# Order of the gather halves and the hid transposes in the expert loop of a two-block transformer kernel

**Profiler page.** One profiled execution on the slowest core, in us unless ns is written; L12 is line 12 of the kernel. 1 busy time (PEld: TensorE's weight loads), 2 busy tenths in 40 slices (PEclk: granted clock), 3 DMA queues, 4 the chain that ended last, 5 costly groups with the idle time before them and its releaser, 6 DMA issues.

```text
span 2086.5 us, 23576 instructions
## 1 busy us (share of the span) xinstructions
PE 2021.3 (97%) x9700; PEld 1277.4 (61%) x9700; DVE 660.6 (32%) x1253; ACT 441.0 (21%) x888; POOL 291.9 (14%) x260
## 2 busy tenths in 40 slices
PE   8999999999999999999999999989999999899998
PEld 6764444434446664344443447878788768787886
DVE  2331111111112341111111115498610155985112
ACT  2311011101012311010101104444210144433101
POOL 1300000000000300000000006770000277500002
PEclk9999999999999999999999999999999999999999
DMA  9346999999996347999999993453234545431351
GB/s 352 121 172 276 428 429 428 429 428 429 428 363 217 121 182 313 428 428 428 428 429 428 429 389 101 156 195 112 68 121 164 202 141 192 159 125 55 124 203 59
DMA packets 112983, 557.16 MB, mean 267 GB/s; under 512 B 4784, under 2 KB 32976, under 8 KB 87824
## 3 DMA queue, kind: packets, MB, share of 16 engines
q1 hardware_dynamic: 111344, 551.51, 66.4%
q10 hardware_dynamic: 1440, 4.36, 0.6%
q0 software_dynamic: 128, 0.30, 0.1%
HBM read 555.10 MB, written 1.05 MB: 267 GB/s over the span
## 4 chain that ended last, share of the span: by engine, by line
PE 85%; DVE 10%; ACT 2%; issue 2%; DMA 1%; POOL 0%; SPq 0%; POOLq 0%; DVEq 0%; ACTq 0%
PE bank L1566 18%; PE bank L1778 11%; PE bank L1806 11%; PE bank L1780 11%; PE bank L1574 6%; PE bank L1752 6%; PE bank L1558 3%; DVE work L1353 3%; PE bank L1925 3%; PE bank L1635 3%; PE bank L1871 2%; PE bank L1869 2%; PE bank L1870 2%; DVE work L1405 2%; DVE work L1349 1%
## 5 line engine op out<-in xcount | busy, mean ns | idle before, releaser
L1566 PE MATMUL bank<-hT,ring 128*128 128x256 f32 x1504 | 339.5, 383 | 0.0
L655 POOL TENSOR_TENSOR w_lo<-ring,w_hi 128x512 fp32r<-128x512 f32 (+1 forms) x176 | 235.3, 1359 | 543.5 <-ACT w_hi L828 540.8
L1566 PEld LDWEIGHTS bank<-hT,ring 128*128 128x128 f32 x1504 | 286.6, 192 | 38.9 <-issue 0.7
L1778 PE MATMUL bank<-ring,work 128*64 128x512 f32 x512 | 224.5, 594 | 0.0
L1780 PE MATMUL bank<-ring,work 128*64 128x512 f32 x512 | 224.4, 594 | 0.0
L1275 DVE TENSOR_TENSOR work<-work,bank 64x512 f32<-64x512 f32 x64 | 67.3, 1051 | 411.7 <-ACT work L791 411.7
L613 POOL TENSOR_TENSOR stat<-stat,power 128x1 f32<-128x1 f32 (+1 forms) x18 | 10.8, 600 | 1104.0 <-DVE stat L952 1068.9
L791 ACT ACTIVATE work<-bank 64x512 f32<-64x512 f32 x64 | 37.8, 591 | 544.4 <-PE bank L1780 544.4
L1574 PEld LDWEIGHTS bank<-work,h 128*128 128x128 f32 x1088 | 128.5, 192 | 19.8 <-issue 18.0
L1566 PE MATMUL bank<-work,ring 128*128 128x256 f32 x608 | 136.9, 378 | 0.0
L1574 PE MATMUL bank<-work,h 128*128 128x128 f32 x1088 | 133.2, 276 | 1.5 <-DVE small L1233 1.5
(11 more groups left out here) (269 smaller groups left out, 2628.7 us busy)
## 6 DMA issues: line engine op xcount, KB each, us to landing
ring<-w_in_dram SPq DMA_DIRECT2D x38, 2048.0 KB, 9.1
ring<-w_gate_dram SPq DMA_DIRECT2D x32, 2048.0 KB, 12.6
ring<-w_up_dram SPq DMA_DIRECT2D x32, 2048.0 KB, 16.9
ring<-w_down_dram SPq DMA_DIRECT2D x32, 2048.0 KB, 18.4
ring_tail<-w_down_dram SPq DMA_DIRECT2D x16, 2048.0 KB, 19.0
work<-w_gate_dram SPq DMA_DIRECT2D x16, 2048.0 KB, 13.7
work<-w_up_dram SPq DMA_DIRECT2D x16, 2048.0 KB, 18.7
ring_tail<-w_gate_dram SPq DMA_DIRECT2D x16, 2048.0 KB, 14.0
```

The lines of the kernel that those rows point to most:

```text
L655: pool.tensor_tensor(w_lo[:, g % CHUNKS, 0:n], w[:, k], w_hi[:, g % CHUNKS, 0:n], ALU.subtract).then_inc(chunk_lo, 1)
L1566: mm = pe.matmul(dst, w[:, k, f * P:(f + 1) * P], rhs[:, k], start=(k == 0), stop=(k == nk - 1))
L1778: pe.matmul(m_bank(m)[gate, :], lhs, wg[:, k], start=(k == 0), stop=(k == KD - 1), skip_group_check=True)
```

**Starting point.**

| what | value |
|---|---|
| time, median of 3 | 2088.0 us (2087.59 to 2088.24) |
| profiled execution, its own time | 2088.24 us |
| span in the profile | 2086.5 us |
| granted TensorE clock, mean | 0.993 |
| TensorE matmul busy | 2021.3 us (97%) |
| ScalarE / VectorE busy | 441.0 us (21%) / 660.6 us (32%) |
| chain that ended last | PE 85%, DVE 10%, ACT 2%, issue 2%, DMA 1% |
| gather, line 1574 | 1088 matmuls: 32 in each of 32 pairs and 32 ahead of each layer's loop |
| data rate in 30 us stretches of the expert loop (280 to 580 us) | 428 to 429 GB/s, granted clock 1.00 in each |

**Reference program.**

```python
def hierarchical_moe(h, w_rg, b_rg, w_re, b_re, w_gate, w_up, w_down):
    ...
    x_slots = xf[slot_tok].reshape(n_blocks, MOE_BLOCK, d)

    def expert_block(args):
        xb, e = args
        return (jax.nn.silu(xb @ w_gate[e]) * (xb @ w_up[e])) @ w_down[e]

    y_slots = lax.map(expert_block, (x_slots, block_expert)).reshape(cap, d)
    y_assign = y_slots[dest] * g_sorted[:, None].astype(h.dtype)
    y = jax.ops.segment_sum(y_assign, tok_sorted, num_segments=t)
```

**Change tried.** In each pair, TensorE's two gather halves now stand together ahead of the transposes of hid; before, the transposes stood between the two halves. The programs of the other engines are unchanged. ScalarE still copies the gather's first half, then hidT, then the output; VectorE still copies the gather's second half ahead of its half of the output.

```diff
                         if p == 3:
                             pe.wait_ge(M["picked"], i + 2)
-                        m_claim(m0 + T_NEXT)
-                        m_done(gather(m_bank(m0 + T_NEXT), 0, (p + 1) % 4), m0 + T_NEXT)
+                        for half in range(2):
+                            m = m0 + T_NEXT + half
+                            m_claim(m)
+                            m_done(gather(m_bank(m), half, (p + 1) % 4), m)
                         m = m0 + T_HID
                         m_claim(m)
                         m_emptied(m0 + T_GU)
...
                         for f in range(FE):
                             mm = pe.transpose(m_bank(m)[:, f * P:(f + 1) * P], hid[:, b, f * P:(f + 1) * P], ident[:])
                         m_done(mm, m)
-                        m_claim(m0 + T_NEXT + 1)
-                        m_done(gather(m_bank(m0 + T_NEXT + 1), 1, (p + 1) % 4), m0 + T_NEXT + 1)
                         m_claim(m0 + T_OUT)
                         m_claim(m0 + T_OUT + 1)
                         wd = [weights_in(p, 4), weights_in(p, 5)]
```

**Estimate beforehand.** The prediction took TensorE to bound the expert loop, with the weight stream close behind. 32 waits of 0.95 us less 8 gains of 0.15 us gave 29.2 us; 2088.0 + 29.2 = 2117.2 us, predicted as 2117, range 2111 to 2124.

**Effect.**

| what | before | after |
|---|---|---|
| time, median | 2088.12 us (2087.59 to 2089.38) | 2111.2 us (2108.85 to 2112.57) |
| profiled execution, its own time | 2088.24 us | 2113.88 us |
| span in the profile | 2086.5 us | 2112.1 us |
| TensorE matmul busy | 2021.3 us | 2025.6 us |
| one turn of the expert loop | 115.77 us | 118.66 us |

What follows compares the result with a forecast made beforehand.

Steps and rivals of the forecast that it cites:

- Which engine sets the pace: In the expert loop TensorE sets the pace at 115.77 us a turn; no row shows it waiting for a weight.
- the stream gained room: In the expert loop a turn becomes about 119.4 us, so the weight stream, needing 117.5 us, has room again.
- The main cause: In each pair, nothing stands between hid transposes and down product any more while ScalarE copies hidT; 0.95 us a pair.
- the new wait of 0.95 us a pair: Before each pair's down product, TensorE waits for ScalarE's hidT copy plus wake-up: 444.12 + 0.11 - 443.28 = 0.95 us.
- The gain in the first pair of a turn: In each turn's first pair, the second gather half covers the transposes' wait for VectorE's hid, giving back about 0.15 us.
- The sum: Over the expert loop, 32 x 0.95 - 8 x 0.15 = 30.4 - 1.2 = 29.2 us lost.
- The way to no loss: Late weights already hold the fp32 down product, so time stays at 2088 or 2086.8 us; chance of same 0.03.

**Why the prediction was right in its mechanism and too large in its size.**

**Which engine sets the pace: right.** TensorE was said to set the time of the expert loop, 115.77 us a turn, with the weight stream close behind but not waited for. A turn went to 118.66 us, eight turns make 23.1 us, and that is the difference between the medians, 2088.12 and 2111.2 us. The changed kernel has no wait for an expert weight in its trace. The data rate in the loop fell from 428 to 424 GB/s, which is what TensorE uses up in the longer turn, and a gate weight lands 9.6 us after its issue where it took 12.6 (medians), so the stream gained room, as foretold.

**The main cause: right, and shown.** The kernel lost time because TensorE had no work left to do while ScalarE copied hidT. The transposes of hid (0.43 us) are followed by ScalarE's copy of hidT (0.58 us), which the down product needs. The second gather half, 16 records of TensorE or 1.8 us, lay over the copy before; the change moved it ahead of the transposes, and TensorE waited 32 times, 21.6 us in all, in front of the down product. Of the four column blocks of that half, one put back behind the transposes cut the wait from 0.68 to 0.23 us and the loss in the loop to 8.9 us (2099.87 us against 2089.38 for the kernel before on that chip). Two put back removed it (2088.24 us against 2089.38, ratio 0.9998, 0.9987 to 1.0008). A spare ScalarE copy of the same tile ahead of the hidT copy cost nothing in the old order (2089.02 us against 2088.42) and raised the waits to 37.2 us in the new one (2130.34 us).

**The step that failed: the new wait of 0.95 us a pair.** It measured 0.74 us in the second pair of a turn. The working took the end of ScalarE's copy and a wake-up, and subtracted the moment at which the transposes had issued, 0.43 us after the first of them, as if the down product could have begun there. The rows speak against that: the second gather half was 16 records, and from its start to the down product there were 445.16 - 443.28 = 1.88 us, while the first half, of the same 16 records, took 442.85 - 441.06 = 1.79 us. So there was already 0.09 us between gather and down product, which is no new loss, and the half took 0.01 us less in its new place (both halves take 451.08 - 447.51 = 3.57 us). With two blocks put back the same 0.09 us shows: 8 records of 0.89 us, and the down product 446.49 - 445.51 = 0.98 us after the first. The rest is three readings that were each a little long:

| from the first transpose to the down product | predicted | measured after |
|---|---|---|
| first transpose to ScalarE's start | 443.53 - 442.85 = 0.68 us | 451.72 - 451.08 = 0.64 us |
| the copy | 0.59 us | 0.58 us |
| wake-up of TensorE | 0.11 us | 452.36 - 452.30 = 0.06 us |
| sum | 1.38 us | 1.28 us |

0.10 us of these and 0.10 of the gather's end make 0.20 of the 0.21 us between 0.95 and 0.74; the last hundredth is rounding. The first reading was long because in the kernel before ScalarE was still busy with its copy of the gather's first half, from 443.05, and began hidT 0.48 us after it; in the changed kernel it stood idle for 1.64 us and began when the tile was full. The wake-up had been taken from VectorE's hid to the weight load of the transposes in the first pair, another producer than ScalarE.

**The gain in the first pair of a turn: right in kind, half in size.** The transposes there were said to wait 0.15 us for VectorE's hid, and the longer gather to cover it. The rows behind that (VectorE done at 413.77, the weight load at 413.88) show when the transposes began and not how long they were held. These rows of the kernel before give the first pair:

```profile
411.96 2.05 PE L1574 MATMUL bank<-work,h 128*128 128x128 f32 x16
...
413.91 0.63 PE L1794 MATMUL bank<-ident,work 128*128 128x128 f32 x4
...
414.37 1.95 PE L1574 MATMUL bank<-work,h 128*128 128x128 f32 x16
```

and these the same pair after:

```profile
417.76 3.84 PE L1574 MATMUL bank<-work,h 128*128 128x128 f32 x32
...
421.43 0.60 PE L1796 MATMUL bank<-ident,work 128*128 128x128 f32 x4
```

One half before took 413.91 - 411.96 = 1.95 us, 0.16 over the 1.79 of another pair. Both halves after took 3.67 us, still 0.10 over the 3.57 of the second pair (447.51 to 451.08). So 0.10 us of the 0.16 was no wait for hid, and about 0.07 us was given back, not 0.15: the first pair costs 0.67 us, and 3 x 0.74 + 0.67 = 2.89 us is the turn's whole loss.

**The sum.** With the measured terms it is 8 x 2.89 = 23.1 us; the prediction had 29.2, a quarter more. The wait made it 32 x 0.21 = 6.7 us too large, and 0.6 us of that was taken off again by luck, since the gain in the first pairs was set at 1.2 us and measured 0.6. The median of 2111.2 us stands at the bottom edge of the range of 2111 to 2124, and the ratio of 1.0108 gives 2110.6 us on 2088.0. The range reached 6.2 us below the forecast, which is 0.19 us in each of 32 pairs, and the wait was off by 0.21.

**The way to no loss** was that late weights already held the down product, so that the new wait would only move an old one. It did not occur: neither kernel's table of TensorE's waits has a weight of the loop in it.

**What to carry to other kernels.**

An engine that hands a tile to another and needs the answer back should have independent work of its own between the two, at least as long as the way there and back; here that was 1.28 us from the first transpose, and 0.43 us of transposes with 0.98 us of gather up to the down product covered it. More cover than that earned nothing: the kernel before has twice the gather there and the same time. Less cost what was missing: 0.75 us a pair with no gather, and 0.30 us with one block of it. When such a wait is worked out, compare whole intervals between the same two instructions before and after, since a small gap that already stands there is no new loss.

**What the runs showed of the hardware.**

**Copies of ScalarE overlap.** Two copies of 128x512 in fp32, one right behind the other, started 0.48 us apart though each is 0.58 to 0.59 us long, an overlap of about 0.10 us. In the kernel before, the copy of hidT follows that of the gather's first half in the same way, at 443.53 after 443.05. So doubling a copy on the critical path cost 0.49 us a pair, not 0.58. The Trainium skill, page "ScalarE: Activation LUTs", section "What ACT_TABLE_LOAD costs", says that back-to-back ACTIVATEs overlap by about 93 ns, and the trace agrees for copies.

**The clock outside the loop.** The profiled spans differ by 25.6 us, 2.5 us more than the loop's loss. The chain of the changed kernel's profile has two groups of products that are longer than in the kernel before, at 101 us and behind the first expert loop:

```profile
101.33 5.40 PE bank L1635 x8
```

```profile
647.64 8.80 PE bank L1558 x16
```

The same rows of the kernel before:

```profile
101.36 3.70 PE bank L1635 x8
```

```profile
636.06 7.11 PE bank L1558 x16
```

Each is 1.7 us longer. In the second, weight loads follow each other every 0.85 us from 648.26 to 650.82 and every 0.43 us from 651.56 on, and the mean granted clock of the 8.9 us is 0.81: TensorE ran at 1.2 GHz and then at 2.4 GHz, after it had stood idle for 1.15 and 0.77 us between short groups of transposes. The Trainium skill, page "TensorE: Matmul & The Clock Gate", section "What's actually happening", says that the gate passes either half or all of the 2.4 GHz pulses, and the halved step agrees. The idle times alone don't decide it: the kernel before has the same 1.15 and 0.77 us there, and a granted clock of 1.00 in the products behind them.

The first of the two lies ahead of the expert loop, where the programs are the same, so the change can't be its cause. It adds nothing to the difference either, since the kernel before lost as much a little later: at 144.6 us the two chains are 0.04 us apart. The second accounts for 1.7 of the 2.5 us. It is 8.80 and 8.79 us in the two profiles with the order of the change (without and with the spare copy) and 7.11 us in the four others. Whether the order brings it about stays open: one profile of each kernel does not tell, and other products moved between the two lengths where the programs are the same, such as those at 14.5 us, 8.80 us with two blocks put back and with the spare copy in the new order, and 7.10 to 7.11 us in the other four.
